# Compression of cached keys and values: from the start of the kernel into the rounds of two attention stages

**Profiler page.** One profiled execution on the slowest core, in us unless ns is written; L12 is line 12 of the kernel. 1 busy time (PEld: TensorE's weight loads), 2 busy tenths in 40 slices (PEclk: granted clock), 3 DMA queues, 4 the chain that ended last, 5 costly groups with the idle time before them and its releaser, 6 DMA issues.

```text
span 2610.6 us, 50167 instructions
## 1 busy us (share of the span) xinstructions
PE 2528.1 (97%) x17589; PEld 2471.5 (95%) x17589; DVE 1409.1 (54%) x2213; ACT 1330.2 (51%) x1998; POOL 784.7 (30%) x810
## 2 busy tenths in 40 slices
PE   6999999999999998999999999999999998889998
PEld 6999998999999995999999999999999997679997
DVE  6455455654455457654455456644454456766543
ACT  4565443655465336565366433565365434755542
POOL 2333232333133222333233225333133211113331
PEclk8999999999999998999999999999999999889999
DMA  6234443444443440343444343443444363214342
GB/s 221 83 139 145 149 152 112 154 145 142 148 161 145 149 173 21 142 149 141 149 158 148 135 157 145 146 156 142 153 145 156 144 230 116 62 51 159 145 148 98
DMA packets 66306, 366.26 MB, mean 140 GB/s; under 512 B 9154, under 2 KB 21762, under 8 KB 28290
## 3 DMA queue, kind: packets, MB, share of 16 engines
q1 hardware_dynamic: 64530, 356.58, 37.9%
q0 software_dynamic: 1536, 4.20, 0.5%
q10 hardware_dynamic: 144, 4.19, 0.4%
HBM read 361.98 MB, written 4.92 MB: 141 GB/s over the span
## 4 chain that ended last, share of the span: by engine, by line
PE 57%; DVE 2%; ACT 1%; issue 1%; SPq 0%; POOL 0%; DVEq 0%; DMA 0%; POOLq 0%; ACTq 0%
PE bank L326 53%; PE bank L1828 0%; ACT n_p L1914 0%; PE bank L1793 0%; PE bank L1177 0%; PE bank L1849 0%; PE bank L1832 0%; PE bank L1191 0%; PE bank L1806 0%; PE bank L1163 0%; DVE n_ps L2060 0%; PE bank L1844 0%; DVE n_p L2067 0%; DVE w_lo L308 0%; SPq L1706 0%
## 5 line engine op out<-in xcount | busy, mean ns | idle before, releaser
L299 ACT ACTIVATE w_hi<-w_raw 128x1024 fp32r<-128x1024 f32 (+1 forms) x641 | 658.2, 1037 | 744.6 <-PE bank L326 718.5
L326 PE MATMUL bank<-x_hi,w_hi 128*128 128x320 f32 x3336 | 1036.0, 311 | 0.0
L326 PE MATMUL bank<-x_lo,w_hi 128*128 128x320 f32 x3336 | 1030.8, 309 | 0.0
L326 PE MATMUL bank<-x_hi,w_lo 128*128 128x320 f32 x3336 | 1030.8, 309 | 0.0
L308 DVE TENSOR_TENSOR w_lo<-w_raw,w_hi 128x1024 fp32r<-128x1024 f32 (+1 forms) x641 | 833.9, 1336 | 259.9 <-ACT w_hi L299 259.8
L326 PEld LDWEIGHTS bank<-x_hi,w_hi 128*128 128x128 f32 x3336 | 626.3, 188 | 2.1 <-issue 0.6
L326 PEld LDWEIGHTS bank<-x_hi,w_lo 128*128 128x128 f32 x3336 | 626.3, 188 | 1.3
L326 PEld LDWEIGHTS bank<-x_lo,w_hi 128*128 128x128 f32 x3336 | 626.2, 188 | 0.0
L326 PE MATMUL bank<-h_hi,w_hi 128*128 128x320 f32 x1664 | 518.0, 311 | 10.6 <-POOL h_lo L776 5.1
L326 PE MATMUL bank<-h_lo,w_hi 128*128 128x320 f32 x1664 | 516.7, 311 | 0.0
L326 PE MATMUL bank<-h_hi,w_lo 128*128 128x320 f32 x1664 | 516.7, 311 | 0.0
(11 more groups left out here) (294 smaller groups left out, 2076.7 us busy)
## 6 DMA issues: line engine op xcount, KB each, us to landing
w_raw<-stream SPq DMA_DIRECT2D x289, 1024.0 KB, 4.8
w_raw<-stream SPq DMA_DIRECT2D x32, 768.0 KB, 4.1
n_sel<-pool_sel SPq DMA_DIRECT2D x64, 128.0 KB, 2.1
w_raw<-cmp_w SPq DMA_DIRECT2D x4, 1024.0 KB, 9.2
pages<-pool_cmp SPq DMA_DIRECT2D x32, 128.0 KB, 5.0
pages<-pool_cmp POOLq DMA_DIRECT2D x32, 128.0 KB, 5.0
w_new<-cmp_w ACTq DMA_DIRECT2D x1, 4096.0 KB, 13.9
const<-const SPq DMA_DIRECT2D x1, 1533.0 KB, 10.8
```

Of the source, the lines that this page charges most:

```text
L299: act.activation(w_hi[:, (2 * n + half) % HALVES, 0:k, :], raw[:, n % RAW, 0:k, P * half:P * half + P], ACT.Copy).then_inc(hi_ready, 2 if ...
L326: mm = pe.matmul(acc, w[:, s, kk, :], a[:, k0 + kk, :], start=(first and kk == 0 and w is w_hi and a is act_hi), stop=(last and kk == k - ...
```

**Old kernel.**

- median of 3 runs: 2611.84 us (2611.72 to 2612.91)
- span of the profiled execution: 2610.6 us
- TensorE products, busy: 2528.1 us (97%)
- TensorE weight loads, busy: 2471.5 us (95%)
- VectorE, busy: 1409.1 us (54%)
- ScalarE, busy: 1330.2 us (51%)
- GpSimd, busy: 784.7 us (30%)
- TensorE's share of the chain that ended last: 57% (53% of it the stream's products)

**Reference program.**

```python
def _nsa_compress(kf, w1, pe, w2):
    ...
    for m in range(n_parts):
        rows = slice(m * NSA_CMP_STRIDE, (m + 1) * NSA_CMP_STRIDE)
        part = jnp.einsum('bnpgd,pdh->bngh', sub + pe[rows][:, None, :], w1[rows])
        hid = hid + part[:, m:m + n_cmp]
    return jax.nn.gelu(hid) @ w2
```

**Change tried.** The prologue is removed: `pe_past`, `act_past`, `dve_past`, `pool_past` and their loads are gone, and the kernel begins with x, the first two chunks and the splits. The work is done again later, as single fp32 products without a split, with the pages as they are in memory:

- Keys: in the sliding-window stage. Sequence 0 takes the place of the `keep_clock` products ahead of the rounds; sequence r+1 is made in round r, in eight parts of four products between TensorE's steps; the last round sums the bias in their stead (64 products with one column). The gelu follows the last round, and the product with w2 stands at the start of the third mixer's output (`past_keys`). w1 of the keys is loaded during an FFN before it.
- Values: in the sparse stage, sequence 0 ahead of the rounds, r+1 in round r. ScalarE adds the bias, squares and takes the tanh, GpSimd does the four elementwise steps of the gelu, TensorE the product with w2 (`combine`), VectorE copies the result out (`value_copy`).
- To make room, the gathered pages of the sparse stage (`n_sel`) lie in the stream's two slots; the last two weight chunks of that mixer's output are loaded after the rounds that use them.
- In the sliding-window stage the scores move to other PSUM banks, and the first unit's two score products use all 128 rows with queries masked by GpSimd.
- The loads of x and of the constants are cut in two, and 16 products of constants open TensorE's program.

The core of the diff:

```diff
+        def past_keys(pe):
+            pe.wait_ge(w2_landed, 16)
+            pe.wait_ge(key_gelu, 2)
+            for m in range(4):
+                hid = past_z[:, m // 2, :, 64 * (m % 2):64 * (m % 2) + 64]
+                mm = pe.matmul(bank[5][:, :], w2z[:, 0, m // 2, m % 2, :], hid, start=(m == 0), stop=(m == 3))
+            mm.then_inc(keys_made, 1)
+
...
+            if st["mixer"] == "sc":
+                past_keys(pe)
...
+                if st["mixer"] == "sc" and c == 0:
+                    act.wait_ge(keys_made, 1)
+                    act.activation(kcmp_s[:, :, :].rearrange("p b n -> p (b n)"), bank[5][:, :], ACT.Copy)
...
+        def sp_pages(sp, b, kv, slot):
+            of_page = [sp.value_load(pages[0:1, NPAGES * b + r:NPAGES * b + r + 1], min_val=0, max_val=n_pages - 1)
+                       if isinstance(b, int) else
+                       sp.value_load(pages[0:1, bass.ds(NPAGES * b + r, 1)], min_val=0, max_val=n_pages - 1)
+                       for r in range(NPAGES)]
+            for r, pg in enumerate(of_page):
+                sp.dma_start(page_slot[slot][:, r:r + 1, :], A["pool_cmp"][bass.ds(pg, 1), :, P * kv:P * kv + P].rearrange("a p n -> p a n"))\
+                    .then_inc(page_landed[slot], 16)
...
+        def compress(pe, out, w1, slot, part):
+            per = 4 * N_SUB // PARTS
+            for m in range(per * part, per * part + per):
+                ht, c, k = m // (2 * N_SUB), m // N_SUB % 2, m % N_SUB
+                subs = slot[:, :, :].rearrange("p r (g n k) -> p k g r n", g=2, k=N_SUB)[:, k]
+                mm = pe.matmul(out[:, 256 * ht + 1 - c:256 * ht + 1 - c + P], w1[:, N_SUB * c + k, P * ht:P * ht + P],
+                               subs, start=(c == 0 and k == 0), stop=(k == N_SUB - 1),
+                               skip_group_check=(c == 1))
+            return mm
...
-            ("next", 0, "scores mask"), ("next", 1, "scores"), (0, "turn copies"), (1, "turn"), (2, "turn"),
-            ("next", 0, "negate"), (0, "values"), ("next", 2, "scores"), (1, "copies"), ("next", 1, "mask"),
-            (1, "values"), ("next", 1, "negate"), (2, "copies"), ("next", 2, "mask"),
+            ("next", 0, "scores mask"), ("next", 1, "scores"), (2, "hold"), (0, "past"), (0, "turn copies"), (1, "past"), (1, "turn"),
+            (2, "turn"), (2, "past"),
+            ("next", 0, "negate"), (0, "values"), (3, "past"), ("next", 2, "scores"), (4, "past"), (1, "copies"), ("next", 1, "mask"),
+            (1, "values"), (5, "past"), (6, "past"), ("next", 1, "negate"), (2, "copies"), ("next", 2, "mask"),
             (0, "outs"), ("next", 0, "exps"), ("next", 2, "negate"), (0, "remainder"), (1, "outs"),
             ("next", 0, "total"), ("next", 1, "exps"), ("next", 2, "exps"),
-            (2, "values"), ("next", 0, "scale"), ("next", 1, "total"), ("next", 2, "total"), (2, "outs"),
+            (2, "values"), (7, "past"), ("next", 0, "scale"), ("next", 1, "total"), ("next", 2, "total"), (2, "outs"),
             ("next", 1, "scale"), ("next", 2, "scale"), (1, "remainder"), (2, "remainder"))
         KEYS = (2 * P, 4 * P, P + NS_TOK)
 
...
-            def fill(count):
-                pe.wait_ge(std_ready, st["norm"] + 1)
-                keep_clock(pe, bank[4], count)
-
-            pe_in_turning(pe, st, swa_turns, between={1: turn_values}, fill=fill)
-            fill(9)
+            def key(b, part):
+                if part == 0:
+                    pe.wait_ge(w1k_landed, 16 * 8)
+                    pe.wait_ge(page_landed[KEY_SLOT[b]], 16 * NPAGES * (1 + (b >= 6)))
+                    if b:
+                        pe.wait_ge(key_held, b)
+                mm = compress(pe, bank[0], w1_k, page_slot[KEY_SLOT[b]], part)
+                if part == PARTS - 1:
+                    mm.then_inc(key_made, 1)
+
+            def bias(part):
+                if part == 0:
+                    pe.wait_ge(key_held, NB)
+                    pe.wait_ge(cmp_landed, 16)
+                    pe.wait_ge(w1v_landed, 16)
+                k, at = part // 2, 8 * (part % 2)
+                w1, kv, ht = (w1_k, w1_v)[k // 2], k // 2, k % 2
+                for pp in range(at, at + 8):
+                    mm = pe.matmul(bank[0][:, k:k + 1], w1[:, pp, P * ht:P * ht + P], cmp_pe[:, kv, pp:pp + 1],
+                                   start=(pp == 0), stop=(pp == 15))
+                if part == PARTS - 1:
+                    mm.then_inc(bias_summed, 1)
+
+            def first_half():
+                pe.wait_ge(evacuated, st["g0"] + 9)
+                for part in range(PARTS // 2):
+                    key(0, part)
+
+            pe_in_turning(pe, st, swa_turns, between={1: turn_values}, fill=first_half)
+            for part in range(PARTS // 2, PARTS):
+                key(0, part)
...
+            def past(V, part, r, k):
+                if r < NB - 1:
+                    key(r + 1, part)
+                else:
+                    bias(part)
+
+            rounds(pe, SWA_ROUND, dict(scores=scores, turn=turn, values=values, past=past), unrolled=True)
+            pe.wait_ge(key_held, NB)
+            pe.wait_ge(bias_ready, 1)
...
+            def hold(V, u, r, k):
+                act.wait_ge(key_made, r + 1)
+                z = past_z[:, :, bass.ds(r, 1), :].rearrange("p h a n -> p h (a n)")
+                act.activation(z, bank[0][:, :].rearrange("p (h n) -> p h n", h=2)[:, :, 1:1 + P], ACT.Copy).then_inc(key_held, 1)
+
+            rounds(act, SWA_ROUND, dict(exps=exps, copies=copies, outs=outs, scale=scale, hold=hold))
+            act.wait_ge(bias_summed, 1)
+            act.activation(cmp_bias[:, :, :].rearrange("p k h -> p (k h)"), bank[0][:, 0:4], ACT.Copy).then_inc(bias_ready, 1)
+            act.wait_ge(bias_ready, 1)
+            act.wait_ge(key_held, NB)
+            for ht in range(2):
+                z = past_z[:, ht, :, :]
+                act.activation(z, z, ACT.Gelu_apprx_tanh, bias=cmp_bias[:, 0, ht:ht + 1]).then_inc(key_gelu, 1)
...
-                    pool.tensor_copy(at_qst[:, u, :], queries(at_q, r, slice(P * u, P * u + P)))
+                    if u == 0:
+                        for grp in range(2):
+                            pool.tensor_tensor(at_qst[:, 3 * grp, :], queries(at_q, r, slice(0, P)),
+                                               cst("bd")[:, HD * grp:HD * grp + 1].broadcast_to([P, P]), ALU.mult)
+                    else:
...
+        def sp_nsa_out(sp, st):
+            n0 = st["n0"]
+            sp_chunk(sp, n0)
+            sp_chunk(sp, n0 + 1)
+            sp.wait_ge(lo_ready, 2 * n0 + 2)
+            gather(sp, 0, 0)
             sp.wait_ge(evacuated, nsa_st["g0"] + nsa_st["groups"])
             sp.dma_start(n_wk[:, :, :], A["win_k"]).then_inc(win_landed, 16)
...
+            for c in range(2):
+                sp.wait_ge(no_ready, PRIME + 21 + 3 * c)
+                sp_chunk(sp, n0 + 2 + c)
...
-            (2, "inverse"), (0, "values"), (2, "exps block_probs importance"), (0, "remainder"), (2, "block_scores"),
-            (1, "turn"), (2, "block_mask"), ("next", 0, "scores"), (0, "outs"), (2, "select"),
-            ("next", 0, "mask maxima"), (2, "sel_inverse"), ("next", 0, "negate"), (1, "copies values"),
+            (2, "inverse"), (0, "values"), (2, "exps block_probs importance"), (2, "hold cube"), (0, "past"),
+            (0, "remainder"), (2, "block_scores"),
+            (1, "turn"), (1, "past"), (2, "block_mask"), ("next", 0, "scores"), (2, "past"), (0, "outs"), (2, "select"),
+            ("next", 0, "mask maxima"), (2, "sel_inverse"), ("next", 0, "negate"), (1, "copies values"), (3, "past"), (2, "tanh"),
             (2, "sel_exps scale"), ("next", 0, "exps"), (1, "outs"), ("next", 1, "mask"), (2, "copies"),
-            (1, "remainder"), ("next", 1, "scores"), (2, "turn"), ("next", 1, "exps"), ("next", 2, "keep"),
-            ("next", 1, "maxima"), ("next", 2, "scores"), ("next", 1, "negate"), ("next", 0, "inverse gate scale"),
-            ("next", 2, "mask negate"), ("next", 1, "inverse"), (2, "outs"), ("next", 1, "gate scale"),
-            ("next", 0, "turn copies"), (2, "remainder values"))
+            (1, "remainder"), ("next", 1, "scores"), (4, "past"), (2, "turn"), (5, "past"),
+            ("next", 1, "exps"), ("next", 2, "keep"),
+            ("next", 1, "maxima"), ("next", 2, "scores"), (2, "gelu"), (2, "combine"), (6, "past"), ("next", 1, "negate"),
+            ("next", 0, "inverse gate scale"),
+            ("next", 2, "mask negate"), (2, "value_copy"), ("next", 1, "inverse"), (2, "outs"), ("next", 1, "gate scale"),
+            ("next", 0, "turn copies"), (2, "remainder values"), (7, "past"))
...
+            def value(b, part, slot):
+                if part == 0:
+                    pe.wait_ge(page_landed[slot], 16 * NPAGES * (b // 2 + 1 if slot else b // 2 + 3) if isinstance(b, int)
+                               else 8 * NPAGES * (b + (2 if slot else 5)))
```

(147 more changed lines are left out.)

441 lines of the change are left out of this document (135 added, 306 removed).

**Forecast.** The prediction took the prologue as all on the path and TensorE as the sliding-window rounds' new limit. Sum: 2612 - 115 + 21 + 12 + 6 = 2536 us; it predicted 2537 us, range 2512 to 2572.

**Effect.** The edit cost 4.4% of the run time.

The changed kernel takes 2728.47 us (median of 4 runs, 2726.19 to 2732.01), beside 2611.78 us before: ratio 1.0445, 95% interval 1.0428 to 1.0462. It is 117 us slower; 75 us faster was forecast, and the time lies far above the range.

What follows compares the result with a forecast made beforehand.

Steps and rivals of the forecast that it cites:

- The start: Ahead of the weight stream: the first product moves from about 130 to about 15 us, removing some 115 us.
- The price of a product: Moved compression products: 512 fp32 products of 128 columns at 0.133 us each, 4.3 us a round, 68 us in all.
- TensorE as the limit of the sliding-window rounds: Sliding-window rounds: about 6 us each before, TensorE bounds them at 8 us or so, 15 us more over seven rounds.
- The last sliding-window round: Last sliding-window round: 64 single-column bias products, which nothing overlaps, cost 6 us more.
- The sparse rounds: Sparse stage, rounds of 17 us: the parts fit largely into idle time and hold the clock up; 12 us more in all.
- GpSimd's steps: Sparse rounds: four elementwise steps of about 1 us ahead of staging queries cost 1 to 2 us a round, 12 us.
- The rest: First gathered pages wait for a weight slot, and the keys' last product precedes the third mixer's output: 6 us.
- a slower outcome through half clock: Parts stand before every round's chain at half clock, 68 us becoming 136 us: about 2675 us; chance of slower 0.04.

**Why the prediction was wrong.**

The main cause: the 512 moved fp32 products take 261.6 us of TensorE, and the prediction priced them at 68 us: it took the time of one row of the trace for that of a product, which leaves two, and the moved products read columns that lie 32 bytes apart, which nearly doubles each row. The stream of weights does begin 116 us earlier, but the products come back in rounds that TensorE then bounds: the sliding-window rounds grew from 55.0 to 173.1 us and the sparse ones from 146.9 to 233.4 us, so that the kernel went from 2611.8 to 2728.5 us.

- The start. The prediction took the first product of the stream from 130 to 15 us and so 115 us off the time. It went from 130.1 to 14.1 us: this term was right.
- The price of a product, the step that failed. The prediction divided 3.2 us by the 24 rows that fp32 products of 128 columns left in the trace before, and took 0.133 us for the time of a product. But an fp32 product leaves two rows: the program makes 256 products over the keys and the trace shows 512 rows; likewise the 9 identity products (`keep_clock`) stand in the trace before as 18 rows (the line below). So by the prediction's own division a product with consecutive columns costs 0.27 us, not 0.133, and 512 of them about 137 us; once the columns were made consecutive they measured 140.6 us. The division counts the end of a group that runs on under the next step: from start to start in the rounds a product took 0.24 us with consecutive columns and 0.48 us in the changed kernel. The count in the program, set beside the count in the row, would have shown the two rows.

```profile
975.58 2.17 PE L963 MATMUL bank<-const 128*128 128x128 f32 x18
```

- The spacing of its columns. The rows that gave the price had consecutive columns; the moved products read every eighth element of a page, 32 bytes apart. A row then takes 0.256 us. With the keys' columns made consecutive and the values' left 32 bytes apart, the keys' group fell from 130.3 to 68.7 us and the kernel to 2665.9 us; with the pages laid out so that all of them are consecutive, the whole kernel took 2610.7 us, 118 us less. So the spacing alone is worth the whole loss against the kernel before. Of the 74 us that still lie between those 2610.7 us and the forecast, 27 us came off with the bias sum on VectorE and 5 us with later loads of pages; no run splits the other 42 us between the misread count and the rounds' own steps.
- TensorE as the limit of the sliding-window rounds. The prediction said that TensorE would bound them at about 8 us a round. It does bound them, at 19.6 us (the round from 902.62 to 922.21 us): from start to start 15.4 us for a sequence's 32 products and 4.2 us for TensorE's own steps, where 4.3 and 3 us were forecast. The mechanism was right, the size was not.
- The last sliding-window round. Six microseconds were forecast for 64 single-column bias products; they filled 26.2 us. A row with one column took as long as one with 128 at full clock (16 rows in 1.81 us), which makes 14.5 us for their 128 rows, an estimate; the rest came with the granted clock, which went to 0.50 under them. With 128 columns in each of them, on the kernel with consecutive columns, the clock stayed at 1.00 and the kernel was 15 us faster than with one column; with the sum on VectorE and four single-column products at the end, 27 us faster.
- The sparse rounds. The prediction put the parts into TensorE's idle time there and charged 12 us, all for GpSimd. Seven rounds with 15.5 us of products each (from start to start, as in the round from 2270 us), 109 us, and 8 us for the products with w2 made the stage 86.5 us longer, so only some 30 us, a quarter, went where TensorE had been idle or at half clock. With consecutive columns and a quarter of the products, some 2 us a round where the prediction had 4.3, the stage still took 163.9 us, beside 146.9 us before and 159 us forecast: "largely into idle time" was too hopeful even at its own price. What holds the stage there is not shown.
- GpSimd's steps, 12 us in the prediction, did not show: in the kernel with consecutive columns, the bias on VectorE and the later page loads, three of the four cut to an eighth left 2577.3 us beside 2578.8 us, the intervals over each other.
- The rest, 6 us in the prediction, was 28 us: 13.0 us more up to the sliding-window rounds and 15.0 us more up to the sparse rounds. Most of it is again the price of the products, since the first sequence's 32 take the place of 18 or 19 identity products: 14.9 us in place of some 4 us ahead of the sliding-window rounds. With consecutive columns the two stretches were 16.4 us shorter, and 4.1 us more came off when the first value pages were loaded behind the first weight chunks.
- The prediction named a slower outcome through half clock, 2675 us, with 136 us for the products. The time ended beyond it, and not by the clock: it was 1.00 in nearly all of the rounds, below that in the first round of each stage (0.65 from 882 to 886 us, 0.50 from 2222 to 2230 us) and at 0.50 in the last sliding-window round. That 136 us is near the 140.6 us of consecutive columns is chance: the two rows of a product make it, at full clock.

The change is worth having with other columns: with the page layout, the bias on VectorE and the later page loads the kernel takes 2578.8 us, 0.9875 of the time before (0.9857 to 0.9893).

**What to carry to other kernels.**

Before a row of the profile is used as a price, its count is set beside the count of the program's loop: an fp32 product leaves two rows here, so that time by count is half of a product, while the stream's fp32r products leave one row each under the same `f32`. The price holds only for the same spacing of the operand's columns, so a product that reads every eighth element wants a row of its own kind, or a layout that makes its columns consecutive. Work that moves into the "idle" time of an engine lengthens the stage once that engine has no waits left: here some 117 us of TensorE's work made a stage of 146.9 us longer by 86.5 us.

**What the runs showed of the hardware.**

- The moving operand's spacing: a row of an fp32 product with 128 columns took 0.138 us with columns 4 or 8 bytes apart (70.5/512 in runs of 16, 70.4/512 at 8 bytes), 0.252 us at 16 bytes (128.8/512) and 0.257 us at 32 bytes (131.4/512). The count and the shapes of the products were the same in all of them. It fits the sentence on 16-byte lines in the Trainium skill, page "SBUF — State Buffer", section "Door 1: The DMA port swizzle".
- The clock under narrow products: while TensorE ran 64 fp32 products with one column and a few steps between them, with its busy column at 10.00 of 10 us, the granted clock was 0.50 (from 1030 to 1050 us), the lower of its two levels (1.2 GHz); with 128 columns in each of them it was 1.00 (2.4 GHz), and they took 15.8 us in place of 26.2 us. At a clock of 1.00 a row with one column took 0.113 us, and one with 128 columns 0.112 to 0.118 us. A full busy column of the profile does not mean that the clock is held.
